# Interleaving layer 0's pooling branch with its input-norm pipeline, through steppable pipes

## The chip, the cores and the metric

The kernel runs on the 8 NeuronCores of one Trainium2 chip, one sequence of the batch on each core; no core talks to another. A core has TensorE (PE, matrix products; PEld is its weight load), VectorE (DVE), ScalarE (ACT), GpSimd (POOL) and SyncE (SP), each working through its own instruction queue in order, and 16 DMA engines fed from the queues of SP and POOL. The metric is the device time in microseconds of the slowest core.

## What is computed

One step of a 2-layer encoder trunk. Each core has 2048 prompt tokens and 64 sample tokens of width 1024. Cut to what the change touches:

```python
h = rmsnorm(x, pre_g) * (1.0 + scale) + shift          # scale, shift from silu(c) @ ada_w + ada_b
z = h @ w_in
a, g_a, u, v_b, g_b, q, k, v_c, g_c, z_lr, g_m = split_cols(z)
y_a, new_hist = pool_mixer(a, pool_hist, pos0, pool_w, pool_scale)   # trailing means, windows 2/4/8/16
y_a = y_a * silu(g_a)
# branches B (spatial gating) and C (gated linear attention) follow from the other columns of z
m = gm_a * (y_a @ w_oa) + gm_b * (y_b @ w_ob) + gm_c * (y_c @ w_oc)
x = x + gate * rmsnorm(m @ w_out, post_g)
```

`pool_mixer` takes 4 groups of 128 channels; group g has the trailing mean over 2, 4, 8 or 16 tokens minus the token itself, then a 128x128 product and a scale for each channel.

## The kernel before

The program is written out by Python loops; a small scheduler (`S.op`, `S.dma`) appends each instruction to its engine's queue in the order of the calls and puts in the semaphore waits that its reads and writes need. So the order of the calls is the order on each engine, and nothing is reordered later. Every operation is recorded through a helper, so the profile gives a helper's line: L430 a group of matmuls (`mm`), L439 several small groups, L446 transposes on PE, L451 an activation on ACT, L455, L459, L463 and L466 the DVE forms (tensor_tensor, tensor_scalar, scalar_tensor_tensor, copy), L93 a DMA.

Nearly all on-chip memory is one tensor, `arena`, cut by hand into regions: `hT` (the normalized, transposed tokens), `ycat` (the 16 channel groups of the three branches' outputs), `mT` (also used as scratch), constants, a weight region `WA`, a small scratch. `Mem.claim` gives a region to new owners and makes their first writers wait for the last users of the old ones. PSUM is 8 banks handed out in turn by `psum()`. Weights are queued in the order of their use; a chunk's DMAs are issued on POOL's queue when `close` of an earlier chunk makes room.

Layer 0 goes through these stages, in this order of calls:

1. `small_params` and `ada`: small constants, and the modulation from six weight chunks of `ada_w`.
2. The input norm, 17 tiles of up to 128 tokens (`TILES`), as a software pipeline of seven stages: `p0_ld` (a token tile's DMA on SP's queue, into one of 8 buffers `xt`), an empty one, `sq` (ACT, sum of squares), `sc` (DVE, one small scaling), `nrm` (ACT: Ln, Exp, and a scaled copy), `tp` (PE: eight 128x128 transposes), `md` (DVE: two passes over 128x1024 with scale and shift, into `hT`). `pipeline` calls the stages of one step last stage first, so step k holds md(k-6), tp(k-5), nrm(k-4), sc(k-3), sq(k-2), ld(k).
3. Phase A, the pooling branch, 20 items: 5 blocks (four of 512 tokens, one of 64) by 4 groups. `pA_s0` does two projections on PE (8 matmuls each: `a`, then its gate), a copy and a Silu on ACT, 1 to 4 shifted adds and a subtraction on DVE (in block 0 also a correction of the first 15 columns, and in the first three blocks a copy of the last 15 columns for the next). `pA_s1`, two steps later, does one matmul with `pool_w` and one gating product on DVE into `ycat`. A block's projections read the `hT` tiles of that block: four tiles for a block of 512.
4. Phase B (LayerNorm of `v_b` by tiles, then the gating by blocks), phase C (gated linear attention), the merge with the output projections, and the output stage, which for layer 0 is fused with the input norm of layer 1.

Layer 1 has no stage 1 or 2 of its own and starts with phase A.

```python
            for step in range(n + ns - 1):
                for si in order:
                    i = step - si
                    if 0 <= i < n:
                        stages[si](i)
```

Of the kernel before, what the change touches and what calls it, by code (L numbers as in the profile page):

```python
# [6 lines left out]
F32 = mybir.dt.float32  # L7
BF16 = mybir.dt.bfloat16
AF = mybir.ActivationFunctionType
ALU = mybir.AluOpType  # L10
# [187 lines left out]
def build_program():  # L198
# [49 lines left out]
    with ExitStack() as es:  # L248
# [222 lines left out]

        def pipeline(stages, n, filler=None, order=None):
            ns = len(stages)
            if order is None:
                order = list(reversed(range(ns)))
            for step in range(n + ns - 1):
                for si in order:
                    i = step - si
                    if 0 <= i < n:
                        stages[si](i)  # L480
                if filler is not None and step >= n - 1:
                    filler()
# [127 lines left out]
        for l in range(DEPTH):  # L610
# [5 lines left out]

            if l == 0:
# [4 lines left out]
                xt = [b0.alloc([128, 1024], F32, f"xt{i}") for i in range(8)]  # L622

                def p0_ld(t):
                    c0, R = TILES[t]
                    xa, xr = xt[t % 8]
                    S.dma("sp", xa[0:R, :], x_src[c0:c0 + R, :], [r_x1s[t], need(WQ[0]["ada"][3])[1]], [xr])
# [4 lines left out]
                pipeline([p0_ld, p0_nop] + p0_stages(0, b0, lambda t: xt[t % 8], b0, pool_xn=False), NTILE)  # L632

            Mem.claim(R_YC[0], R_YC[1], [r for rl in r_yc_t for r in rl])
            bA = Bump(arena, *R_MT)
            abuf = [bA.alloc([128, 15 + 512], F32, f"abuf{g}") for g in range(4)]
            tA = [bA.alloc([128, 15 + 512], F32, f"tA{i}") for i in range(3)]
            dT = [bA.alloc([128, 512], BF16, f"dT{i}") for i in range(4)]
            sga = [bA.alloc([128, 512], F32, f"sga{i}") for i in range(4)]
            fx, r_fx = bA.alloc([128, 16], F32, "fx")  # L640
            hrow, r_hrow = bA.alloc([16, 512], F32, "hrow")
            orow, r_orow = bA.alloc([16, 512], F32, "orow")
            wa_v, wa_r = need(WL["a"])
            wg_v, wg_r = need(WL["ga"])
            ctxA = {}

            def pA_s0(it):
                bi, g = divmod(it, 4)
                c0, W, tl = BLOCKS[bi]
                rh = [r_hT_t[t] for t in tl]  # L650
                if bi == 0 and g == 0:
                    for gg in range(4):
                        S.op("dve", lambda v, o=abuf[gg][0][:, 0:15]: v.memset(o, 0.0), [], [abuf[gg][1]])
                if bi == 4 and g == 0:
                    S.dma("sp", hrow[0:15, :], spool[l], [], [r_hrow])
                    pb, pr = psum()
                    transposes([(pb[:, gg * 16:gg * 16 + 15], hrow[0:15, gg * 128:(gg + 1) * 128], ident_f[0:15, 0:15])
                                for gg in range(4)], None, [r_hrow, r_identf], [pr])
                    for gg in range(4):
                        dve_copy(abuf[gg][0][:, 0:15], pb[:, gg * 16:gg * 16 + 15], [pr], [abuf[gg][1]])  # L660
                ab, ar = abuf[g]
                w = POOL_W[g]
                pa, par = psum()
                mm(pa[:, 0:W], [(wa_v[:, k, g * 128:(g + 1) * 128], hT[:, k, c0:c0 + W]) for k in range(8)],
                   [wa_r] + rh, [par])
# [24 lines left out]
                if bi < 3:  # L690
                    dve_copy(ab[:, 0:15], ab[:, W:W + 15], [ar], [ar])
# [493 lines left out]
```

## Time and profile before

| | us |
|---|---|
| timed runs | 2000.96 and 2174.84, median 2087.9 |
| profiled execution, device time | 2013.8 |
| its span on the slowest core (core 1) | 2012.2 |
| spans of the 8 cores in it | 1981.8 to 2012.2 |
| busy in that span: PE / DVE / ACT / POOL | 1735.3 / 932.7 / 751.4 / 199.1 |

The profile is of one execution and shows the slowest core. Times inside it are counted from the start of the span. "Busy" of an engine is the time in which it executed something; the idle time in brackets behind a timeline row is that of the engine just before the row, with what ended it. The granted clock of PE is given as a share of its full speed.

### The profile page before, as it was taken

The numbers are of one execution on the slowest core, as the hardware profiler recorded it, in microseconds if no ns is written. First come the engines' busy times: TensorE is split into PE (matmuls) and PEld (weight loads), VectorE is DVE, ScalarE is ACT, GpSimd is POOL, SyncE is SP. The second block draws the span as 40 slices with busy tenths as digits, with TensorE's granted clock in tenths as the row PEclk, the third lists the DMA queues.
The fourth block names the chain that finished last, engine by engine and source line by source line (L and its number), as shares of the span: only waits on it lengthen the run. The fifth ranks groups of instructions, "written<-read, shape, count | busy, mean of one in ns | idle before, by whom it ended". The sixth has DMA issues, their size and how long they took to land.

```text
span 2012.2 us, 32380 instructions; the slowest of 8 cores (1981.8 to 2012.2 us)
## 1 busy us (share of the span) xinstructions
PE 1735.3 (86%) x11052; PEld 938.9 (47%) x11052; DVE 932.7 (46%) x1749; ACT 751.4 (37%) x1651; POOL 199.1 (10%) x163
## 2 busy tenths in 40 slices
PE   2368899888876999999976899898988599999996
PEld 1134346666642444444433434566665244444443
DVE  1487632444443344443597853244444434434355
ACT  0552223555563222222484323344555432222233
POOL 2000400000000100000241040000000100000025
PEclk9579998888898999999996999897888699999998
DMA  9941112000035734204582030500000612420245
GB/s 148 225 75 19 21 29 43 1 1 1 1 53 106 99 45 53 32 1 64 132 251 49 2 43 4 79 7 1 1 1 4 102 22 32 53 32 1 42 147 199
DMA packets 103540, 111.81 MB, mean 56 GB/s; under 512 B 7690, under 2 KB 92298, under 8 KB 103376
## 3 DMA queue, kind: packets, MB, share of 16 engines
q0 software_dynamic: 84592, 61.19, 23.3%
q1 hardware_dynamic: 18788, 48.56, 7.2%
q8 instruction: 92, 1.51, 0.3%
q14 instruction: 68, 0.56, 0.1%
HBM read 151.13 MB, written 19.78 MB: 85 GB/s over the span
## 4 chain that ended last, share of the span: by engine, by line
PE 61%; DVE 15%; issue 9%; ACT 7%; DMA 6%; DVEq 1%; another core or an unknown queue 1%; POOL 0%; ACTq 0%; POOLq 0%; SPq 0%
PE bank L430 51%; PE bank L439 8%; DVE arena L463 6%; ACT arena L451 6%; DVE arena L455 5%; DVE arena L459 3%; DMA arena<-ada_w 2%; DMA arena<-w_in 2%; PE bank L446 2%; DVE arena L734 1%; DMA o_gla<-arena 1%; DVEq L135 1%; ACT L451 1%; DMA arena<-sgla 1%
## 5 line engine op out<-in xcount | busy, mean ns | idle before, releaser
L430 PE MATMUL bank<-arena 128*128 128x512 bf16 (+4 forms) x6956 | 1361.3, 356 | 76.2 <-DVE arena L455 33.4
L430 PEld LDWEIGHTS bank<-arena 128*128 128x128 bf16 (+3 forms) x6956 | 610.8, 100 | 783.1 <-issue 164.1
L451 ACT ACTIVATE arena<-bank 128x512 f32<-128x512 f32 (+6 forms) x888 | 460.3, 530 | 788.5 <-PE bank L430 419.3
L455 DVE TENSOR_TENSOR arena<-bank,arena 128x512 f32<-128x512 f32 (+5 forms) x396 | 262.2, 664 | 449.0 <-PE bank L430 380.5
L439 PE MATMUL bank<-arena 128*128 128x128 bf16 (+5 forms) x3328 | 330.8, 255 | 71.2 <-ACT arena L451 34.5
L463 DVE SCALAR_TENSOR_TENSOR arena<-bank,arena 128x256 bf16<-128x256 f32 (+6 forms) x414 | 231.4, 559 | 269.0 <-PE bank L439 174.6
L439 PEld LDWEIGHTS bank<-arena 128*128 128x128 bf16 (+3 forms) x3328 | 267.6, 118 | 133.1 <-issue 93.8
L451 ACT ACTIVATE arena<-arena 128x1 f32<-128x1 f32 (+5 forms) x409 | 200.2, 497 | 315.7 <-DVE arena L463 130.8
L455 DVE TENSOR_TENSOR arena<-arena 128x512 bf16<-128x512 f32 (+13 forms) x388 | 251.1, 647 | 95.0 <-ACT arena L451 65.1
L446 PE MATMUL bank<-arena 128*128 128x128 bf16 (+5 forms) x768 | 86.8, 270 | 120.1 <-ACT arena L451 55.2
L459 DVE TENSOR_SCALAR arena<-arena 128x256 f32<-128x256 f32 (+2 forms) x270 | 73.0, 272 | 143.8 <-ACT arena L451 125.9
L446 PEld LDWEIGHTS bank<-arena 128*128 128x128 bf16 (+5 forms) x768 | 65.5, 127 | 147.5 <-issue 142.2
L93 POOL DMA_DIRECT2D arena<-w_in x48 | 42.4, 884 | 782.2 <-PE bank L430 651.6
L1089 POOL TENSOR_TENSOR arena<-arena 128x1024 f32<-128x1024 f32 (+1 forms) x34 | 79.9, 2349 | 152.7 <-DVE arena L455 127.7
L451 ACT ACT_TABLE_LOAD x36 | 46.2, 1283 | 78.0 <-DVE arena L459 35.2
L455 DVE TENSOR_TENSOR arena<-arena,bank 128x512 bf16<-128x512 bf16 (+1 forms) x80 | 44.9, 590 | 49.1 <-ACT bank L451 49.1
L451 ACT ACTIVATE bank<-bank 128x512 f32<-128x512 f32 (+1 forms) x80 | 38.5, 509 | 70.1 <-PE bank L430 69.9
L751 POOL TENSOR_TENSOR arena<-arena 128x512 bf16<-128x512 f32 x32 | 40.5, 1266 | 57.6 <-DVE arena L459 47.6
L459 DVE TENSOR_SCALAR arena<-bank,arena 128x512 f32<-128x512 f32 (+1 forms) x34 | 27.5, 809 | 31.9 <-ACT arena L451 31.0
L93 POOL DMA_DIRECT2D arena<-ada_w x12 | 10.5, 889 | 320.6 <-PE bank L439 267.4
L451 ACT ACTIVATION_READ_ACCUMULATOR arena<-bank 128x1 f32 (+1 forms) x204 | 39.9, 196 | 0.0
L93 POOL DMA_DIRECT2D arena<-w_oa x8 | 6.1, 759 | 267.4 <-PE bank L439 266.9
(25 smaller groups left out, 93.6 us busy)
## 6 DMA issues: line engine op xcount, KB each, us to landing
arena<-w_in POOLq DMA_DIRECT2D x22, 1024.0 KB, 17.6
arena<-xin SPq DMA_DIRECT2D x32, 512.0 KB, 11.2
arena<-ada_w POOLq DMA_DIRECT2D x12, 1024.0 KB, 17.7
arena<-w_in POOLq DMA_DIRECT2D x24, 512.0 KB, 6.3
x1s<-arena SPq DMA_DIRECT2D x16, 512.0 KB, 12.4
arena<-x1s SPq DMA_DIRECT2D x16, 512.0 KB, 5.3
y<-arena SPq DMA_DIRECT2D x16, 512.0 KB, 3.3
arena<-w_oc POOLq DMA_DIRECT2D x8, 512.0 KB, 6.2
```

The source lines that it names most:

```text
L93: return e.dma_start(out=out, in_=in_, **kw)
L135: engine.wait_ge(sems[sem], val)
L430: ins = pe.matmul(out, lhsT=l, rhs=r, start=(i == 0), stop=(i == n - 1))
L439: ins = pe.matmul(out, lhsT=l, rhs=r, start=(i == 0), stop=(i == n - 1))
L446: ins = pe.transpose(out=out, in_=in_, identity=idn)
L451: S.op("act", lambda a, out=out, in_=in_, func=func, kw=kw: a.activation(out=out, in_=in_, func=func, **kw), reads, writes)
L455: S.op("dve", lambda v, o=out, a=in0, b=in1, op=op: v.tensor_tensor(out=o, in0=a, in1=b, op=op), reads, writes)
L459: v.tensor_scalar(out=o, in0=a, scalar1=s1, scalar2=s2, op0=op0, op1=op1), reads, writes)
L463: v.scalar_tensor_tensor(out=o, in0=a, scalar=s, in1=b, op0=op0, op1=op1), reads, writes)
L734: S.op("dve", lambda v, o=st_[0:R, 0:6], i=pvb[0:R, :]: v.bn_stats(out=o, in_=i), [pvr], [str_])
L751: g_.tensor_tensor(out=o, in0=a, in1=b, op=ALU.mult), [vr_, r_sgug], [r_vnb_t[t]])
L1089: g.tensor_tensor(out=o, in0=a, in1=b, op=ALU.add), [xr, tr], [xr])
```

## The change

Three things are done.

- `pipeline` becomes a class `Pipe` whose `step()` emits one step; `run()` steps to the end. What `pipeline` emits stays as it was.
- Phase A's set-up and stages go into `make_phaseA`, which returns its `Pipe` and a closing function. In layer 1 it is run as before. In layer 0 the norm is stepped, and after each of its steps up to two steps of phase A are emitted, as long as the next item's block has all its tiles behind it (`items_done` counts tiles whose `md` has been called).
- So that both can live at once, the norm's token buffers `xt` go from 8 to 7 (its buffers no longer reach into the region where phase A has its own), and the claim of `ycat` is split: groups 0 to 3 ahead of phase A, 4 to 7 ahead of phase B, 8 to 15 ahead of phase C.

The core of the diff (the body of `pA_s0` and `pA_s1` is only indented):

```diff
+        class Pipe:
...
+            def items_done(self):
+                return max(0, min(self.n, self.k - (self.ns - 1)))
...
+            def step(self):
+                if self.done():
+                    return False
+                for si in self.order:
+                    i = self.k - si
+                    if 0 <= i < self.n:
+                        self.stages[si](i)
+                if self.filler is not None and self.k >= self.n - 1:
+                    self.filler()
+                self.k += 1
+                return True
...
+            def make_phaseA():
+                Mem.claim(R_YC[0], R_YC[0] + 4 * NT * 2, [r for rl in r_yc_t[0:4] for r in rl])
+                bA = Bump(arena, *R_MT)
...
+                return Pipe([pA_s0, (lambda it: None), pA_s1], 20), finish_A
...
-                xt = [b0.alloc([128, 1024], F32, f"xt{i}") for i in range(8)]
+                xt = [b0.alloc([128, 1024], F32, f"xt{i}") for i in range(7)]
...
-                pipeline([p0_ld, p0_nop] + p0_stages(0, b0, lambda t: xt[t % 8], b0, pool_xn=False), NTILE)
-
-            Mem.claim(R_YC[0], R_YC[1], [r for rl in r_yc_t for r in rl])
...
-            pipeline([pA_s0, (lambda it: None), pA_s1], 20)
-            close(WL["a"])
-            close(WL["ga"])
+                P0 = Pipe([p0_ld, p0_nop] + p0_stages(0, b0, lambda t: xt[t % 7], b0, pool_xn=False), NTILE)
+                pipeA, finish_A = make_phaseA()
+                while P0.step():
+                    tdone = P0.items_done()
+                    for _ in range(2):
+                        nxt = pipeA.next_item()
+                        if nxt is None:
+                            break
+                        bi_ = nxt // 4
+                        if (4 * bi_ + 4 if bi_ < 4 else 17) > tdone:
+                            break
+                        pipeA.step()
+                pipeA.run()
+                finish_A()
+            else:
+                pipeA, finish_A = make_phaseA()
+                pipeA.run()
+                finish_A()
+
+            Mem.claim(R_YC[0] + 4 * NT * 2, R_YC[0] + 8 * NT * 2, [r for rl in r_yc_t[4:8] for r in rl])
...
+            Mem.claim(R_YC[0] + 8 * NT * 2, R_YC[1], [r for rl in r_yc_t[8:16] for r in rl])
```

How the instructions then stand on three engines. On PE, layer 0's norm and pooling branch: transposes are the `128x128` rows of L446 (eight a tile), projections and the `pool_w` products the `128x512` rows of L430 (34 are two items).

```order
-L446 MATMUL bank<-arena 128x128 x128
+L446 MATMUL bank<-arena 128x128 x40
+L430 MATMUL bank<-arena 128x512 x32
+L446 MATMUL bank<-arena 128x128 x8
+L430 MATMUL bank<-arena 128x512 x34
+L446 MATMUL bank<-arena 128x128 x24
+L430 MATMUL bank<-arena 128x512 x34
+L446 MATMUL bank<-arena 128x128 x8
+L430 MATMUL bank<-arena 128x512 x34
+L446 MATMUL bank<-arena 128x128 x24
```

The transposes of 16 tiles stood in one piece; now two items of block 0 follow tile 4's transposes, two more follow tile 5's, and so on with block 1 behind tiles 8 and 9.

On DVE, the place where the branch begins, before: the last rows of the norm (`128x8x64`, the half tile), the clearing of four history columns, and the first item's and the second item's rows (`128x526` is the first shifted add of an item).

```order
L455 TENSOR_TENSOR arena<-bank,arena 128x8x64
L455 TENSOR_TENSOR arena<-arena 128x8x64
L653 MEMSET arena 128x15 x4
L455 TENSOR_TENSOR arena<-arena 128x526
L463 SCALAR_TENSOR_TENSOR arena<-arena 128x512
L455 TENSOR_TENSOR arena<-arena 128x15 x2
L466 COPY arena<-arena 128x15
```

And of the change, DVE at the beginning of block 1: the second pass of tile 7's `md`, tile 10's `sc` (L459), then the gating product of an item of block 0 (`bank,arena 128x512`), the first item of block 1, another gating product, the second item, and the first pass of tile 8's `md`.

```order
L455 TENSOR_TENSOR arena<-arena 128x8x128
L459 TENSOR_SCALAR arena<-arena 128x1
L463 SCALAR_TENSOR_TENSOR arena<-bank,arena 128x512
L455 TENSOR_TENSOR arena<-arena 128x526
L463 SCALAR_TENSOR_TENSOR arena<-arena 128x512
L466 COPY arena<-arena 128x15
L463 SCALAR_TENSOR_TENSOR arena<-bank,arena 128x512
L455 TENSOR_TENSOR arena<-arena 128x526
L455 TENSOR_TENSOR arena<-arena 128x524
L463 SCALAR_TENSOR_TENSOR arena<-arena 128x512
L466 COPY arena<-arena 128x15
L455 TENSOR_TENSOR arena<-bank,arena 128x1024
```

Tile 8's `md` stood directly behind tile 7's and tile 10's `sc`; now the vector work of two items is between them.

On ACT, rows of the change around block 0: `128x1 x2` is Ln and Exp of a tile, `128x1024 x2` its scaled copy and the next tile's sum of squares, `bank 128x512 x4` copy and Silu of two items.

```order
L451 ACTIVATE arena<-arena 128x1024 x2
L451 ACTIVATE arena<-bank 128x512 x4
L451 ACTIVATE arena<-arena 128x1 x2
L451 ACTIVATE arena<-arena 128x1024 x2
L451 ACTIVATE arena<-bank 128x512 x4
L451 ACTIVATE arena<-arena 128x1 x2
```

Before, the norm's rows of all 17 tiles came first, and then one piece of 32 rows `bank 128x512` for the four blocks.

## Rows read from the trace of the kernel before

**Rows 1.** The page: busy time by engine, and the chain that ended last
```profile
PE 1735.3 (86%) x11052; PEld 938.9 (47%) x11052; DVE 932.7 (46%) x1749; ACT 751.4 (37%) x1651; POOL 199.1 (10%) x163
PE 61%; DVE 15%; issue 9%; ACT 7%; DMA 6%; DVEq 1%; another core or an unknown queue 1%; POOL 0%; ACTq 0%; POOLq 0%; SPq 0%
```
**Rows 2.** Windows: stretch, length, busy (count) by engine, granted clock, DMA share, GB/s
```profile
74.40:122.90 48.50, 16.71 (x137) 12.85 (x137) 39.94 (x49) 43.22 (x82) 0.00 (x0) 0.50 1.07 195
122.90:187.00 64.10, 61.29 (x293) 27.51 (x291) 53.12 (x97) 20.43 (x33) 0.00 (x0) 0.98 0.01 2
...
187.00:195.50 8.50, 3.53 (x61) 2.73 (x62) 6.30 (x25) 2.05 (x9) 0.87 (x1) 0.90 0.03 6
```
**Rows 3.** Timeline (start, duration, engine, what, [idle before]): norm tiles 3 and 4
```profile
87.61 1.23 DVE L455 TENSOR_TENSOR arena<-bank,arena 128x1024 f32<-128x1024 bf16 x1
...
88.94 1.23 DVE L455 TENSOR_TENSOR arena<-arena 128x1024 bf16<-128x1024 f32 x1
...
90.25 2.82 ACT L451 ACTIVATE arena<-arena 128x1 f32<-128x1 f32 x4
90.45 0.15 DVE L459 TENSOR_SCALAR arena<-arena 128x1 f32<-128x1 f32 x1 [0.28 <-ACT arena L451]
90.64 1.23 DVE L455 TENSOR_TENSOR arena<-bank,arena 128x1024 f32<-128x1024 bf16 x1
```
**Rows 4.** Windows, DVE alone: blocks 1, 2 and 3 of the branch
```profile
144.65:159.39 14.74, 12.99 (x24) 1.00 0.00 1
159.39:174.48 15.09, 12.99 (x24) 1.00 0.00 1
174.48:188.32 13.84, 12.18 (x19) 1.00 0.01 1
```
**Rows 5.** Timeline: end of block 0, a wait in block 1, phase B
```profile
143.98 0.75 DVE L463 SCALAR_TENSOR_TENSOR arena<-bank,arena 128x512 bf16<-128x512 f32 x1
...
150.59 2.32 DVE L455 TENSOR_TENSOR arena<-arena 128x526 f32<-128x526 f32 x3 [0.29 <-ACT arena L451]
...
195.68 32.08 PE L430 MATMUL bank<-arena 128*128 128x512 bf16 x136
```
**Rows 6.** Timeline: the branch's first two items
```profile
122.89 15.70 PE L430 MATMUL bank<-arena 128*128 128x512 bf16 x66
...
125.88 0.14 DVE L653 MEMSET arena<- 128x15 f32 x4
...
126.92 0.71 DVE L455 TENSOR_TENSOR arena<-arena 128x526 f32<-128x526 f32 x1 [0.90 <-ACT arena L451]
...
127.88 1.28 ACT L451 ACT_TABLE_LOAD   x1 [1.06 <-PE bank L430]
128.35 0.45 DVE L455 TENSOR_TENSOR arena<-arena 128x15 f32<-128x15 f32 x2
...
130.66 1.52 DVE L455 TENSOR_TENSOR arena<-arena 128x526 f32<-128x526 f32 x2 [1.58 <-ACT arena L451]
131.35 0.60 ACT L451 ACTIVATE arena<-bank 128x512 f32<-128x512 f32 x1 [0.80 <-PE bank L430]
...
133.81 0.18 DVE L466 COPY arena<-arena 128x15 f32<-128x15 f32 x1 [0.47 <-DVE arena L455]
```
**Rows 7.** Windows, PE alone: stretch, length, busy, granted clock, DMA share, GB/s
```profile
125.00:126.00 1.00, 1.00 (x5) 0.74 0.00 0
...
192.00:194.00 2.00, 0.56 (x14) 0.95 0.05 8
...
200.00:201.00 1.00, 1.00 (x5) 0.69 1.20 208
```
**Rows 8.** DMA: second branch weight from issue to landing; all token loads
```profile
39.62 0.87 POOL L93 DMA_DIRECT2D arena<-w_in  x1 [0.79 <-PE bank L430]
...
arena<-w_in POOLq DMA_DIRECT2D x1, 1024.0 KB, 46.0
...
DMA to landing us min/median/max: 8.2/10.1/13.3
```

## What I predict, and why

> **What bounds the kernel now.** I read the page first. TensorE (PE) is busy 86% of the span and carries 61% of the chain that ended last; VectorE (DVE) carries 15% [rows 1]. That is an average over stages, and the change touches one short stage: the input norm of layer 0 (17 token tiles) and the pooling branch behind it. So next come the busy times of that stretch [rows 2]. From 74.4 to 122.9 us the norm runs: ACT is busy 43.2 of 48.5 us, DVE 39.9, PE only 16.7, at the half clock of 0.50. From 122.9 to 187 the branch runs: PE is busy 61.3 of 64.1, DVE 53.1, ACT 20.4. The tail (the 64-token block) ends at about 195.5. The reader is to see that PE and ACT trade places, but DVE is loaded in both halves: 39.9 + 53.1 + 6.3 = 99.3 us of the 121.1 us. An overlap can fill holes of PE and ACT as it likes; it cannot end before DVE's work does, so all that is to be had is DVE's idle time, 121.1 - 99.3 = 21.8 us. Some 4 us of this are the fill before the first tile, and short gaps between dependent vector instructions stay in any order.
>
> The timeline then gives the pace of each half. In the norm a tile takes DVE 87.61 to 90.27 when nothing is waited for (two passes and the scalar row: 2.66 us), and ACT 2.82 us (Ln, Exp, Copy, Square); the 90.45 row shows DVE waiting 0.28 us for ACT [rows 3]. So ACT sets the norm's pace and DVE is 0.16 us a tile behind it. In the branch a block of four items takes 14.74, 15.09 and 13.84 us with DVE busy 12.99, 12.99 and 12.18 [rows 4]; in the first of these the one recorded idle piece of any size is 0.29 us [rows 5], so the block without waits is about 14.45. The branch is as much DVE's as PE's.
>
> **The change, part by part.** Nothing is removed from or added to PE, DVE, POOL or the DMA queues; instructions change place. Call T the moment at which PE starts a block's first projection, which needs the last of that block's four normalized tiles. What follows T is on record, since the branch starts once before [rows 6]: T = 122.89; DVE's first add, right behind ACT's copy of the first projection, at 126.92, T + 4.03; then the Silu's table load of 1.28 us; the second item's first add at 130.66, T + 7.77, after 1.58 us of idle DVE; the second Silu ends at 131.95, T + 9.06; the second item's vector work ends at 133.99, T + 11.1.
>
> *The starts.* Before, this happens once, and while PE fills its first bank DVE still has two norm tiles to do, so it idles 0.90 us only. After, it happens four times, once a block, and the block's own last norm tile is what PE waits for; the next norm tile stands on DVE behind both items. DVE is in order, so it idles.
> - Block 0: tile 3 is done at 88.94 + 1.23 = 90.17 and PE's transposes of tile 4 about 0.3 us later, so T is 90.5. DVE is free at 90.6 and has its first add at 94.5: 3.9 us of idle against 0.90. Cost **+3.0**. (The hole of 1.58 us is in both.)
> - Blocks 1 to 3: two gating products left over from the block before (0.67 us from start to start, 143.98 to 144.65 [rows 4, 5]) fall into the two holes. First hole 4.03 - 0.67 = 3.4. The first item here is 0.5 us shorter (no correction of the first 15 columns, 0.45 [rows 6]), so the second hole is 2.1 - 0.67 = 1.5. Sum 4.9 a block. Before, these blocks idled 0.3, 0.6 (the second is 0.35 longer at the same busy time) and, I take it, as much in the third: about 0.5. Cost 4.4 x 3 = **+13.2**.
>
> *The norm's pace.* Between the starts DVE has work in its queue and sets the pace itself, at 2.66 instead of 2.82. The 12 full tiles from tile 4 on and the half one take 90.64 to 125.88 = 35.2 now [rows 3, 6]; at DVE's pace 12 x 2.66 + 1.5 = 33.4. Gain **-1.8**.
>
> *ACT's tables.* Silu on the one side and Ln/Exp on the other ask for different tables. Before, the stretch has two loads. After, Silu and Ln alternate for six pairs of items: twelve more, 12 x 1.28 = 15.4 us on ACT, which is busy 65.7 of the 121 us (43.2 + 20.4 + 2.1). I cost them at nothing, because DVE covers them: after a pair's second Silu (T + 9.06) ACT needs 1.28 + 2.82 for load and norm step and 0.60 for the next copy, T + 13.8; DVE, from T + 11.1 (10.6 in blocks 1 to 3), needs 2.66 + 0.67 and comes to the next add at T + 14.4 (13.9). The cover is 0.1 to 0.6 us thick. Without it each load is paid. By this case's own row a load is 1.28 us. The Trainium skill (ScalarE: Activation LUTs, "Table sets: the hidden batching unit") says to batch activations by table set and not by function, which speaks against this change; its section on what a load costs adds a drain, 2.66 us a switch; by that figure twelve would be an estimated 32 us of ACT and, were they all on the path, the sum 2060. No row here shows such a drain.
>
> *PE's clock.* It stays at 0.50 through the norm, rises 2 to 3 us into the branch's stream, holds, fell between 192 and 194, after a tail in which PE was mostly idle, and rose again at 200, 5 us into the next stage's stream, which begins at 195.68 [rows 5, 7]. Between two bursts of the new order PE has only transposes for about 14 us, so I let each block start at half clock, as T did. If all four rose as late as at 200, the second projection would come about 1.1 us later: +4.5 in all. If the clock never fell, the first projection would take 1.7 us less: -7. The own range takes in both.
>
> *The smaller edits.* One load buffer less (7 for 8): tile 7's load is issued when tile 0 is normalized (about 78) instead of in the first burst, and is wanted by ACT at about 92; loads take 8.2 to 13.3 us to land [rows 8]. Nothing, with 0.7 us to spare at worst. The weights of the branch are now wanted at 90 instead of 123: the second of the two is issued at 39.62 and lands 46.0 us later, at 85.6 [rows 8], wanted at T + 3.3 = 94. Nothing. The output region is claimed in three parts; its users have finished long before in either order. The branch's own transfers (its history in and out) belong to the last items and stay behind all token loads on SP's queue; POOL's queue issues what it did, at the same closings of chunks.
>
> **Sum.** 3.0 + 13.2 - 1.8 = +14.4. Placed on the clock: block 0's vector work ends at 114, three tiles more give T = 122; 4.9 + 14.45 + 4 x 2.66 = 30 a block gives T = 152 and 182 for blocks 2 and 3; 182 + 4.9 + about 13.3 + 1.5 (half tile) + the tail of 7.4 (188.3 to 195.7, [rows 5]) = 209, against 195.7: +13.4. I take +14. Behind the branch PE is the bound and all transfers wait for chunks to be closed, so it passes through undiminished: 2013.8 + 14 = **2028**. The profiled execution is 0.6% above the shorter of the two timed runs (2000.96, which would become 2015) and 3.5% under their median of 2087.9; I forecast for executions like the profiled one.
>
> **Rivals.**
> - *The overlap pays* (faster). DVE's holes at the four starts close and its old ones go: of the 21.8 us, 4 of fill and some 3 in the tail remain, so at best -15: 1999. For it speaks that PE idles 32 of 48.5 us in the norm. The Trainium skill (Perfetto Trace Analysis, "Optimization Strategy") names interleaving regimes of different bounding engines as a gain; here rows 2 show DVE near its limit in both. It decides where a start costs DVE less than (3.0 + 13.2 - 14.4) / 4, about 0.5 us more than before, and even at full clock it costs over 2. Chance 0.10.
> - *Table loads on the path.* The thin cover above fails and the loads of each pair are paid: +15.4 on top, 2043. Chance 0.12.
> - *PE stays at half clock in the bursts.* Each group of eight matmuls then takes 3.4 us: the second item's add moves from T + 7.8 to T + 11.0, the third item's waits 2.6 and the fourth's 3.2: +9 a block, +36: 2064. Against it: 2 to 3 us of stream were enough at 125. Chance 0.07.
> - *No net change*: starts cost half of what I say and the faster pace pays the rest, 2014. Chance 0.06.
>
> **Numbers.** The forecast has 0.65, own range 2021 to 2036 (2013.8 + 14 - 7, and 2013.8 + 14 + 4.5 with 4 more for small waits). The range reaches down past the case of no net change to 2003, just above the shorter timed run, since two executions of one kernel lie 0.6% apart, and up to 2045, past the table case; the half clock and the best overlap are left out, with 0.17. About 2% (40 us) is what a measurement of this kernel can tell from no change: only the half-clock rival passes it: slower 0.06, faster 0.02, within 0.92.
>
> **What the new profile would show.** Right: four pieces of idle DVE of 3 to 4 us, each ended by ACT's copy of a block's first projection, and four shorter ones behind; 14 loads of tables where 2 were; DVE busy about 99 us in a stretch that ends near 209; PE's clock at 0.50 at each start; block 1 starting near 122. Wrong: a DVE without such pieces (overlap pays); DVE idle before third items, ended by ACT (tables); bursts of matmuls wholly at 0.50; or a shift that later stages swallow.

## The result, and the profile after

The change makes the kernel 0.8% slower: the time after is 1.0076 times the time before, 95% interval 1.0054 to 1.0099, from 12 executions after, with a mean of 2015.4 us, and 7 before, with a mean of 2000.1 us, measured side by side. That is +15.2 us, interval +10.8 to +19.8. (The medians over all executions, 2015.8 us after and 2003.15 us before, and the 2087.9 us shown for the kernel before also count disturbed executions, in which the cores of one die ran at a lower clock; no ratio here counts them.) The profiled execution of the changed kernel took 2016.95 us; its slowest core is core 5, with a span of 2015.0 us.

The page of the changed kernel, busy time by engine:

```profile
PE 1738.8 (86%) x11052; PEld 938.0 (47%) x11052; DVE 932.3 (46%) x1749; ACT 766.0 (38%) x1663; POOL 199.0 (10%) x163
```

Beside [rows 1], DVE has the same 1749 instructions and nearly the same busy time; ACT has 12 instructions and 14.6 us more. They are table loads (ACT loading another set of function tables); no other work was added. The stretches that answer to [rows 2] (the last one ends where phase B begins; columns as there):

```profile
74.40:122.90 48.50, 29.71 (x149) 14.71 (x149) 34.62 (x60) 33.63 (x58) 0.00 (x0) 0.69 1.01 195
122.90:187.00 64.10, 41.60 (x213) 19.82 (x212) 46.94 (x68) 38.56 (x58) 0.00 (x0) 0.84 0.00 1
187.00:209.00 22.00, 14.62 (x123) 8.30 (x122) 16.62 (x40) 5.44 (x15) 0.87 (x1) 0.87 0.01 3
```

PE and ACT are now busy side by side, as the change means them to be. But DVE, which was busy 39.94 and 53.12 us in the first two stretches, is now busy 34.62 and 46.94 and needs until 209.

To compare kernels I measure the **stage** on each core: from the norm's first pass over tile 0 on DVE to the first statistics row of phase B (BATCH_NORM_STATS2). Median and range of the 8 cores: before 120.1 us (119.5 to 121.1), after 137.0 us (136.2 to 138.2). So the stage alone has +16.9 us, which covers the whole difference in time, as far as its interval tells. DVE's busy time in the stage is 98.9 us of 120.2 before (core 1) and 98.1 us of 138.2 after (core 5): its idle time goes from 21.3 to 40.1 us. The view of DVE's waits over the stage (waiting line, what it waited for: us in total, times, longest), first the kernel before, then after:

```profile
DVE arena L455 <- ACT arena L451: 4.3, 7, 1.6
```

```profile
DVE arena L455 <- ACT arena L451: 25.6, 14, 4.1
```

One kind of wait has grown by 21.3 us: a shifted add that waits for ACT's copy of a projection. The timeline of DVE in the changed kernel has these pieces, three a block, here those of blocks 0 and 1 and the first ones of blocks 2 and 3 (the third of block 0 is 0.17):

```profile
90.16 0.71 DVE L455 TENSOR_TENSOR arena<-arena 128x526 f32<-128x526 f32 x1 [4.08 <-ACT arena L451]
94.32 1.51 DVE L455 TENSOR_TENSOR arena<-arena 128x526 f32<-128x526 f32 x2 [2.01 <-ACT arena L451]
...
121.85 0.71 DVE L455 TENSOR_TENSOR arena<-arena 128x526 f32<-128x526 f32 x1 [3.79 <-ACT arena L451]
...
125.72 1.52 DVE L455 TENSOR_TENSOR arena<-arena 128x526 f32<-128x526 f32 x2 [1.39 <-ACT arena L451]
...
132.48 2.32 DVE L455 TENSOR_TENSOR arena<-arena 128x526 f32<-128x526 f32 x3 [0.99 <-ACT arena L451]
...
152.95 0.71 DVE L455 TENSOR_TENSOR arena<-arena 128x526 f32<-128x526 f32 x1 [3.79 <-ACT arena L451]
...
183.78 0.71 DVE L455 TENSOR_TENSOR arena<-arena 128x526 f32<-128x526 f32 x1 [3.77 <-ACT arena L451]
```

Block 2 goes on with 1.20 and 0.99, block 3 with 1.50 and 1.37. Against the first branch item of before, which waited 0.90 [rows 6], each block's first item now finds DVE idle for about 3.8 us; the second waits again, and so does the third, which the prediction did not have.

The starts of the blocks on PE, and of phase B:

```profile
85.74 9.46 PE L430 MATMUL bank<-arena 128*128 128x512 bf16 x32
...
117.49 9.16 PE L430 MATMUL bank<-arena 128*128 128x512 bf16 x33 [1.84 <-DVE arena L459]
...
148.59 8.97 PE L430 MATMUL bank<-arena 128*128 128x512 bf16 x33 [1.84 <-DVE arena L459]
...
179.49 9.10 PE L430 MATMUL bank<-arena 128*128 128x512 bf16 x34 [2.16 <-DVE arena L455]
...
209.06 16.17 PE L430 MATMUL bank<-arena 128*128 128x512 bf16 x64
```

From start to start blocks 0 to 2 take 31.75, 31.1 and 30.9 us; the last block with the tail takes 29.6.

### The profile page after: what moved, and what is told of

It is laid out like the page before. It is cut to its first block, busy times and chain, and to the rows that moved or that the text cites. A ratio compares the mean times of both kernels' runs of the same rounds, so it can differ in the third digit from the quotient of the medians.

```text
span 2015.0 us, 32316 instructions; the slowest of 8 cores (1986.9 to 2015.0 us)
## 1 busy us (share of the span) xinstructions
PE 1738.8 (86%) x11052; PEld 938.0 (47%) x11052; DVE 932.3 (46%) x1749; ACT 766.0 (38%) x1663; POOL 199.0 (10%) x163
## 4 chain that ended last, share of the span: by engine, by line
PE 62%; DVE 15%; issue 9%; ACT 7%; DMA 4%; DVEq 1%; another core or an unknown queue 0%; ACTq 0%; POOL 0%; POOLq 0%; SPq 0%
PE bank L430 51%; PE bank L439 8%; DVE arena L463 7%; ACT arena L451 6%; DVE arena L455 5%; DVE arena L459 3%; DMA arena<-ada_w 2%; PE bank L446 2%; DMA arena<-w_in 1%; DVE arena L782 1%; ACT L451 1%; DVEq L135 1%; DMA o_gla<-arena 1%; DMA arena<-sgla 0%
## 5 line engine op out<-in xcount | busy, mean ns | idle before, releaser
L430 PE MATMUL bank<-arena 128*128 128x512 bf16 (+4 forms) x6956 | 1370.8, 358 | 82.0 <-DVE arena L455 41.8
L430 PEld LDWEIGHTS bank<-arena 128*128 128x128 bf16 (+3 forms) x6956 | 612.5, 101 | 794.2 <-issue 180.9
L439 PE MATMUL bank<-arena 128*128 128x128 bf16 (+5 forms) x3328 | 329.4, 254 | 65.9 <-ACT arena L451 30.4
L446 PE MATMUL bank<-arena 128*128 128x128 bf16 (+5 forms) x768 | 83.4, 262 | 119.1 <-ACT arena L451 41.8
L459 DVE TENSOR_SCALAR arena<-arena 128x256 f32<-128x256 f32 (+2 forms) x270 | 72.7, 271 | 138.4 <-ACT arena L451 120.4
L446 PEld LDWEIGHTS bank<-arena 128*128 128x128 bf16 (+5 forms) x768 | 63.5, 124 | 146.2 <-issue 139.3
L459 DVE TENSOR_SCALAR arena<-bank,arena 128x512 f32<-128x512 f32 (+1 forms) x34 | 27.5, 809 | 31.8 <-ACT arena L451 30.9
```

What stands on the lines that cost most here:

```text
L430: ins = pe.matmul(out, lhsT=l, rhs=r, start=(i == 0), stop=(i == n - 1))
L439: ins = pe.matmul(out, lhsT=l, rhs=r, start=(i == 0), stop=(i == n - 1))
L446: ins = pe.transpose(out=out, in_=in_, identity=idn)
L459: v.tensor_scalar(out=o, in0=a, scalar1=s1, scalar2=s2, op0=op0, op1=op1), reads, writes)
```

## Experiments

The theory: the loss is DVE's idle time at the block starts. DVE executes in order; a block's first projections wait for the block's own last norm tile, and what DVE could do meanwhile (the next norm tile) stands in its queue behind the items. Rivals: the twelve added table loads; PE's half clock; a shared resource that the two pipes fight over. Where a kernel has a ratio, it is to the kernel before, side by side; without one there is a single execution, which can lie 10 us off, and only the stage is read.

```
kernel           stage, us (8 cores)       time / time before
before           120.1 (119.5-121.1)
after            137.0 (136.2-138.2)       1.0076 [1.0054, 1.0099]
e1_serial        119.9 (119.6-120.8)       0.9978 [0.9959, 0.9996]
e2_copygate      137.9 (136.1-138.7)       1.0070 [1.0050, 1.0090]
e3_tilelater     132.4 (132.2-133.2)       1.0053 [1.0031, 1.0076]
e4_split         138.1 (136.7-139.5)       1.0065 [1.0036, 1.0093]
e5_banks         135.9 (134.0-136.6)       1.0068 [1.0038, 1.0098]
e6_pairs         127.1 (126.1-127.9)       1.0040 [1.0018, 1.0061]
e7_warm          131.8 (131.1-135.5)       1.0053 [1.0029, 1.0078]
e8_pairs_light   118.8 (117.5-119.6)
e9_serial_light  112.2 (111.8-113.0)
e10_hist         123.3 (122.2-124.2)
e11_pool         120.8 (120.1-121.3)       0.9992 [0.9966, 1.0018]
e12_pool_copyg.  118.1 (117.3-119.4)
```

**The order alone.** Everything of the change stays (7 buffers, split claims, `make_phaseA`), but the norm runs to its end first:

```diff
-                while P0.step():
...
-                        pipeA.step()
+                P0.run()
                 pipeA.run()
```

> The change with the interleaving alone taken back: Pipe, make_phaseA, 7 token buffers and the split claims stay, but the norm is stepped to its end before the branch begins. Stage = from the first pass over tile 0 on DVE to the first BatchNorm row of phase B, median of the 8 cores: 120.1 us before, 137.0 with the change. Theory (the loss is DVE's wait at the start of each block, and comes from the order alone): stage 120, time within 0.2% of before. Rival (one token buffer less, or the split claims, cost something): stage above 122.

The stage is 119.9, that of before, and DVE's waits for ACT are back to 5.9 us:

```profile
DVE arena L455 <- ACT arena L451: 5.9, 7, 2.2
```

So the whole loss comes from the interleaving; buffers, claims and early weights cost nothing. (That this kernel measures 0.2% under before at the same stage is not explained.)

**The table loads.** Layer 0's Silu becomes a copy, and the loads in the stage are gone:

```diff
-                    act(sg_[:, 0:W], pg[:, 0:W], AF.Silu, [pgr], [sgr])
+                    act(sg_[:, 0:W], pg[:, 0:W], AF.Silu if l else AF.Copy, [pgr], [sgr])
```

> The changed kernel with layer 0's gate activation Silu replaced by a plain copy, so that ACT needs no other table inside the interleaved stretch (the gate's values are left out; the number and sizes of activations stay). Theory (table loads are mostly covered by DVE, and show only where a load stands ahead of the second or third item's copy): stage 131 to 134, 3 to 6 us under the change's 137.0. Rival (table loads are on the path): twelve loads of 1.28 us go, stage 122 or less.

Expected 131 to 134 by the theory that I held then (loads part of the second and third holes), at most 122 by the rival: both missed. The stage stays at 137.9, and the holes are the same to 0.01 us in most places; DVE's waits in this kernel, the total, a first and a third item:

```profile
DVE arena L455 <- ACT arena L451: 25.2, 13, 4.1
```

```profile
122.43 0.71 DVE L455 TENSOR_TENSOR arena<-arena 128x526 f32<-128x526 f32 x1 [3.79 <-ACT arena L451]
...
133.06 2.32 DVE L455 TENSOR_TENSOR arena<-arena 128x526 f32<-128x526 f32 x3 [0.99 <-ACT arena L451]
```

In this order the loads are wholly covered. What the second and the third item wait for is PE's projection (without the loads ACT itself waits for PE ahead of both copies); ACT merely passes it on.

**A block one tile later.** The first projection no longer waits for the tile just normalized:

```diff
-                        if (4 * bi_ + 4 if bi_ < 4 else 17) > tdone:
+                        if (4 * bi_ + 4 if bi_ < 4 else 17) > tdone - 1:
```

> The changed kernel with a block released one tile later (its four tiles and one more must be done). Then DVE has a norm tile of 2.66 us in its queue ahead of the first item while PE fills the first bank. Theory: the first hole of blocks 1 and 2 falls from 3.8 to about 1.2, that of block 3 to about 2.3 (the half tile), block 0's stays since there PE's next transposes wait for ACT: stage about 130, 7 us under the change. Rival (tables, or PE at half clock, set the time): stage 137, no change.

The stage falls by 4.6 us to 132.4, near the expected 130. In block 1 the first hole all but closes (before the edit 3.79), but the second stays and the third grows:

```profile
120.49 0.71 DVE L455 TENSOR_TENSOR arena<-arena 128x526 f32<-128x526 f32 x1 [0.76 <-ACT arena L451]
...
124.16 1.52 DVE L455 TENSOR_TENSOR arena<-arena 128x526 f32<-128x526 f32 x2 [1.19 <-ACT arena L451]
...
132.15 2.32 DVE L455 TENSOR_TENSOR arena<-arena 128x526 f32<-128x526 f32 x3 [2.22 <-ACT arena L451]
```

The freshness of the last tile is one part; block 0, which has no other work to put in, still waits 3.68.

**DVE's part of an item later.** An item's adds and its subtraction (`pA_s0b`) go two branch steps behind its projections, the product one step behind the adds:

```diff
+                def pA_s0b(it):
...
+                if l == 0:
+                    return Pipe([pA_s0, (lambda it: None), pA_s0b, pA_s1], 20), finish_A
```

> The changed kernel with layer 0's branch step split: projections, copy and Silu stay where they are, an item's DVE work is called two branch steps later, so that DVE always has norm tiles or the previous pair's adds in its queue while PE fills the next pair's banks. Theory (DVE's holes at the starts are the loss): the holes of 3.8 and 1.2 to 2.0 us go at all four starts, DVE runs nearly without waits, stage 114 to 119, which is 1 to 6 us under before; time 0 to 0.3% under before. Rival (table loads on the path): stage stays above 130. Rival (PE's half clock): stage above 125.

A miss: expected 114 to 119, measured 138.1. The adds no longer wait for ACT (0.7 us in all), but the gating products now wait for PE. The total over the stage, and the largest one:

```profile
DVE arena L463 <- PE bank L430: 20.6, 16, 6.5
```

```profile
102.66 0.75 DVE L463 SCALAR_TENSOR_TENSOR arena<-bank,arena 128x512 bf16<-128x512 f32 x1 [6.48 <-PE bank L430]
```

The small `pool_w` product that a gating product needs stands on PE behind the projections of the next items. The stall had only changed its place: moving one stage between two in-order engines trades a wait on one for a wait on the other.

**The banks.** In the changed kernel the second hole on PE in block 1 is this (norm tile 8's first pass on DVE reads a PSUM bank; the third item's `pool_w` product and projections stand behind it on PE; the third item's add, at 132.48 above, comes after them):

```profile
128.22 1.22 DVE L455 TENSOR_TENSOR arena<-bank,arena 128x1024 f32<-128x1024 bf16 x1
...
129.58 6.63 PE L430 MATMUL bank<-arena 128*128 128x512 bf16 x30 [2.49 <-DVE arena L455]
```

PE starts 0.14 us after the pass has ended: the bank that comes next in turn is the norm's. The edit gives the transposes two banks of their own:

```diff
-                pb, pr = psum(hold=True)
+                pb, pr = psum(acc=True) if own else psum(hold=True)
...
+                nrot[0] = 6
                 while P0.step():
```

> The changed kernel with two PSUM banks kept for the norm's transposes alone, and the other six handed out in turn to the branch. In the changed kernel's trace the third item of a block waits about 1 us on DVE (0.99, 0.99, 1.37) because PE's next product takes the bank that the norm's first pass is still reading. Theory (this wait is a bank's, and was missing from the predicted sum): these three waits go, the first and second holes stay, stage 133 to 135 against 137.0. Rival (the third item waits for ACT's queue, not for a bank): no change, 137.

The stage falls by 1.1 us to 135.9, a little less than expected. The third item's wait goes from 0.99 to 0.63 in blocks 1 and 2 and vanishes in block 3 (1.37 before); the first holes stay:

```profile
132.75 2.32 DVE L455 TENSOR_TENSOR arena<-arena 128x526 f32<-128x526 f32 x3 [0.63 <-ACT arena L451]
```

What is left is ACT's own queue. Behind the second item's gate ACT goes through a table load, a norm tile and the third item's copy without a wait, and the copy ends at 132.65:

```profile
128.00 1.28 ACT L451 ACT_TABLE_LOAD   x1
...
132.08 0.57 ACT L451 ACTIVATE arena<-bank 128x512 f32<-128x512 f32 x1
```

PE had begun that item's products at 127.57, and the load is longer than the 0.63 us, so here it is on the path. In the changed kernel the bank hid this: there the same copy waits for PE, but only 0.26 us longer than for ACT's queue. (This is read from the rows; no run of this order takes out both the bank and the loads.)

**PE's clock.** To the kernel with its own banks, eight matmuls whose product is never read are added in each norm step that has no branch step, from tile 5 on:

```diff
+                    if tdone > 4 and pipeA.next_item() is not None and (
+                            4 * (pipeA.next_item() // 4) + 4) > tdone:
...
+                        mm(pw[:, 0:512], [(wa_k[:, k, 0:128], hT[:, k, 0:512]) for k in range(8)],
+                           [wa_kr] + r_hT_t[0:4], [pwr])
```

> The two banks as in e5, and in the norm-only steps between two bursts eight extra 128x512 matmuls on PE each step (their product is not used), so that PE's clock does not fall. Theory (the first hole is 3.3 us of PE at half clock and 0.6 of ACT): the granted clock is 1.0 at the starts of blocks 1 to 3, the first hole falls from 3.8 to 2.1 there, stage 4 to 5 us under e5. Rival (the clock does not matter at the starts, DVE waits for the copy in ACT's queue): stage as e5.

This is the clearest of the experiments, since the cores of one execution split. On cores 0, 2, 4, 5 and 6 the granted clock held at the starts of blocks 1 and 2; on 1, 3 and 7 it fell. Core 0, DVE's first item of block 1 and PE's window ahead of it:

```profile
120.10 0.71 DVE L455 TENSOR_TENSOR arena<-arena 128x526 f32<-128x526 f32 x1 [2.11 <-ACT arena L451]
```

```profile
118.00:120.00 2.00, 2.00 (x11) 1.00 0.73 182
```

And core 7:

```profile
122.45 0.71 DVE L455 TENSOR_TENSOR arena<-arena 128x526 f32<-128x526 f32 x1 [3.61 <-ACT arena L451]
```

```profile
120.00:122.00 2.00, 2.00 (x6) 0.53 0.26 73
```

Eleven matmuls in two microseconds against six. The first hole of block 1 is 2.10 or 2.11 on the five cores and 3.6 to 3.8 on the three, that of block 2 2.11 against 3.4 to 3.6. At the start of block 3 the clock fell on the five as well (0.56 to 0.64 while DVE waited), and there the hole is 3.0 on core 0 and 3.7 to 3.8 on the others:

```profile
178.66 0.71 DVE L455 TENSOR_TENSOR arena<-arena 128x526 f32<-128x526 f32 x1 [3.02 <-ACT arena L451]
```

The stage is 131.1 to 132.2 against 135.4 to 135.5. So half clock at two starts is worth 3 to 4 us of the 17; the expectation, 1.00 at three starts, held at two of them, on five cores. In the changed kernel the clock is low at every start, as in these windows on PE:

```profile
117.50:119.50 2.00, 2.00 (x5) 0.50 0.65 185
...
148.60:150.60 2.00, 2.00 (x5) 0.50 0.03 8
```

**Everything at once.** Own banks, the branch in pairs of items, a pair's adds one step behind its projections, and its `pool_w` products one more step later, ahead of the next projections on PE:

```diff
+                    return Pipe([two(pA_s0), two(pA_s0b), two(pA_s1)], 10), finish_A
...
-                    for _ in range(2):
+                    for _ in range(1):
```

> The banks as above, and the branch stepped in pairs of items with three steps: both items' projections, copies and Silus; one pair later their adds on DVE; one pair after that both pool products and both gating products, which stand ahead of the next pair's projections on PE. So every product of PE that DVE waits for is ordered at least one norm tile ahead of it. Theory (the holes at the block starts are the loss): from block 1 on no DVE wait of more than 1 us at a start, block 0 keeps 2 to 3 us; a cycle of four tiles and four items takes 25 (DVE's own work) to 27 us (ACT's work of 21.2 and its waits) instead of 31; stage 116 to 124, time within 0.3% of before, 0.5 to 0.9% under the change. Rival (PE at half clock or the tables set the pace): stage above 130.

127.1, short of the 116 to 124 expected. From block 1 on there are no holes of more than 1 us at the starts, and a block takes 25.4 us on PE instead of 31. But block 0 still stalls, and the end has a new wait: a transpose on PE waits for the history's load, which SP issues only there, and DVE waits for the transpose.

```profile
91.27 0.71 DVE L455 TENSOR_TENSOR arena<-arena 128x526 f32<-128x526 f32 x1 [1.42 <-ACT arena L451]
95.38 1.52 DVE L455 TENSOR_TENSOR arena<-arena 128x526 f32<-128x526 f32 x2 [1.97 <-ACT arena L451]
...
104.23 1.22 DVE L455 TENSOR_TENSOR arena<-bank,arena 128x1024 f32<-128x1024 bf16 x1 [2.84 <-PE bank L446]
...
192.74 0.57 PE L446 MATMUL bank<-arena 15*128 15x15 f32 x4 [3.51 <-DMA arena<-spool]
...
193.48 0.44 DVE L466 COPY arena<-bank 128x15 f32<-128x15 f32 x4 [4.17 <-PE bank L446]
```

Loading the history ahead of the norm (`hist_ld()` is called before the pipes start) takes that away:

> e6 with the sample's 15 history rows loaded ahead of the norm instead of at the branch's last block. In e6's trace DVE waits 4.2 us there, for that load, which SP issues only behind the output of the prompt's last rows. Theory (e6's long drain is partly this load): that wait falls under 0.7 us, stage 123 to 124 against 127.1. Rival (the drain is paced by PE's and DVE's products in turn): stage 126 or more.

123.3, as expected; 0.62 us of the wait is left.

**Is DVE the reason that there is nothing to gain?** All windows of layer 0 are set to 2, so that six adds of a block fall away, in the paired order and in the serial one:

```diff
-                    w = POOL_W[g]
+                    w = POOL_W[g] if l else 2
```

> e6 (branch in pairs, DVE's products ordered ahead) with layer 0's windows all set to 2, so that each item has one shifted add instead of 1, 2, 3 or 4 (six adds of 0.70 us a block are left out). Theory (in both halves DVE is the bound, so an overlap has almost no room; with less DVE work it has): a cycle of four tiles and four items falls from 25.4 to 21 or 22 us, where ACT's work of 21.2 takes over; stage 112 to 117 against 127.1. Rival (DVE is not what bounds the interleaved stretch): stage 125 or more.

> e1 (the change without its interleaving) with the same six adds a block left out. Theory: with the norm ahead of the branch, PE's four items of 3.67 us each (14.7 a block) bound the branch anyway; only the first block and the tail gain; stage 116 to 119 against 119.9. Then interleaving beats the serial order by some 3 us with light DVE work, where it loses 7 with the full. Rival (DVE bounds the serial branch outright): stage 105 or less.

Both missed. The paired order comes to 118.8 (from 127.1), the serial one to 112.2 (from 119.9): lightening DVE gives the serial order as much, and it stays ahead by 6.6 us. That overlap pays as soon as DVE has room is refuted for this paired order; with DVE busy only 19.27 us, a block still takes 24.6 (the counts are PE, its weight load, DVE, ACT and POOL):

```profile
110.60:135.16 24.56, 19.06 (x102) 9.52 (x101) 19.27 (x33) 20.09 (x33) 0.00 (x0) 0.85 0.34 79
```

**Adds on GpSimd.** The real computation again: each item's first shifted add moves to POOL (1.06 to 1.63 us there), on top of the early history load.

```diff
+                        S.op("pool", lambda e, o=pt[g][0][:, 1:15 + W], a=ab[:, 1:15 + W], b=ab[:, 0:14 + W]:
+                             e.tensor_tensor(out=o, in0=a, in1=b, op=ALU.add), [ar], [pt[g][1]])
```

> e10 with the first shifted add of each item of blocks 0 to 3 moved from DVE to POOL, which is idle in this stretch (16 adds over 128x526; the row of POOL's nearest add, 128x512 in the next stage, has 1.27 us; on DVE one takes 0.70). Theory (DVE bounds the interleaved stretch): a cycle falls from 25.4 to 22 or 23, stage 113 to 117 against 123 of e10 and 120.1 before; time 0.2 to 0.4% under before. Rival (POOL's adds slow DVE's, or ACT is already the bound): stage 121 or more.

120.8 where 113 to 117 was expected: the stage of before, and no difference in time that can be measured (0.9992, interval 0.9966 to 1.0018). A block takes 25.0 us. Part of what was taken off DVE came back: beside an add on GpSimd a row of DVE can take about twice its time. The same subtraction, first alone, then beside one:

```profile
121.46 0.68 DVE L463 SCALAR_TENSOR_TENSOR arena<-arena 128x512 bf16<-128x512 f32 x1
...
122.69 1.29 POOL L693 TENSOR_TENSOR arena<-arena 128x526 f32<-128x526 f32 x1 [5.29 <-ACT arena L451]
123.24 1.29 DVE L463 SCALAR_TENSOR_TENSOR arena<-arena 128x512 bf16<-128x512 f32 x1 [0.18 <-DVE arena L455]
```

Sixteen adds of 0.70 us are 11.2 us, but DVE's busy time in the stage fell only from 97.8 to 93.0. On this core ten of its rows are longer than in the kernel before this step, all ten beside an add on GpSimd, by 6.25 us together. So the rival that GpSimd's adds slow DVE holds for about half of what was moved. I took ACT's loop with its four table loads to be what bounds the rest, and removed them:

> The kernel with the first adds on GpSimd, with layer 0's Silu replaced by a copy, so that Ln, Exp and the branch's activations need no table changes in this stretch (layer 0's gate values are then not silu(g); only the time is read). Theory: once DVE is relieved, ACT's loop of a block bounds the interleaved order, four norm tiles at 2.8, eight evictions at 0.6, four table loads at 1.28 and what it waits for PE at a start. Without the loads the loop is 5.1 us shorter, until DVE takes over at about 22: a block's cycle on PE goes from 25.0 to 22 or 23, the stage (first norm pass on DVE to the first row of phase B) from 120.8 to 111 to 115, block 0 included. Rival: something else bounds it by now (PE at half clock in the bursts, or DVE still), and the loads are as covered as they were in the changed kernel: cycle 24.5 or more, stage 119 or more.

The stage comes to 118.1, just under the rival's 119 and well above the theory's 111 to 115. Of the 2.6 us 2.1 were won by the start of block 1 (medians of the cores); the two cycles behind it shortened by 0.2 and 0.6. DVE's gating pairs at the starts of blocks 1 and 2, first with the table loads, then without:

```profile
108.39 1.41 DVE L463 SCALAR_TENSOR_TENSOR arena<-bank,arena 128x512 bf16<-128x512 f32 x2 [0.51 <-PE bank L430]
...
133.43 1.41 DVE L463 SCALAR_TENSOR_TENSOR arena<-bank,arena 128x512 bf16<-128x512 f32 x2 [0.37 <-PE bank L430]
```

```profile
110.77 1.41 DVE L463 SCALAR_TENSOR_TENSOR arena<-bank,arena 128x512 bf16<-128x512 f32 x2 [0.51 <-PE bank L430]
...
136.03 1.40 DVE L463 SCALAR_TENSOR_TENSOR arena<-bank,arena 128x512 bf16<-128x512 f32 x2
```

25.0 and 25.3 us on these two cores. The time that ACT won it spends waiting; the windows of that block on PE show who is full (DVE is the third count, ACT the fourth), again first with the loads, then without (the second window runs on to the next block's projections and is 0.9 us longer than a cycle):

```profile
107.64:132.68 25.04, 19.50 (x103) 9.64 (x102) 22.29 (x35) 20.16 (x33) 4.84 (x4) 0.84 0.43 91
```

```profile
110.02:136.20 26.18, 20.37 (x105) 9.65 (x104) 23.75 (x37) 17.12 (x32) 4.82 (x4) 0.83 0.55 101
```

With the loads DVE is busy 22.3 of 25.0 us, its waits in that block add up to 1.0 us, and the rest is gaps of under 0.15 us. So the theory of ACT's loop falls for these cycles; DVE's own row of instructions sets them once more, and 2.0 of its 22.3 us are the lengthening beside GpSimd. Without that a block would take an estimated 23 us, the 22 or 23 that was expected; no run shows it. In the order before, four norm tiles and a block take 4 x 2.82 + 14.74 = 26.0 us [rows 3, 4]: some 1 to 2 us a cycle is all that the best order found gains, and block 0 and the last block, where there is little to overlap with, take it back.

## Why the prediction was right, and where it was not

**The bound was read rightly.** That DVE is loaded in both halves and its idle 21.8 us the most that any overlap could win was step one; no version with all of DVE's work came near it. The best of these, with the history loaded early, left DVE idle for 25.6 us of its stage (123.4 less 97.8 busy, core 5), the kernel before for 21.3.

**The starts** were the right mechanism, and the two holes of each were nearly the right size: forecast 3.9 and 1.58 in block 0, measured 4.08 and 2.01; forecast 3.4 and 1.5 (sum 4.9) in the others, measured sums of 5.18, 4.99 and 5.27.

**The term that was mis-sized** is the sum of a block: it had no term for the third item. Its wait of 0.99, 0.99 and 1.37 makes 3.35 us. The cost of a block was therefore 6.0 to 6.6 us of holes, not 4.9; cycles of 31.75, 31.1 and 30.9 came where 31.5, 30 and 30 stood, and 29.6 for the last block with the tail where 27 did. From block 0's start to phase B that is 123.3 instead of 118.5 us. The prediction costed banks nowhere; and it would have read a wait ahead of a third item, ended by ACT, as the table loads. For the changed kernel that reading was wrong: without loads the wait is the same 0.99. With own banks it falls to 0.63 or nothing, and for the 0.63 the reading is right. With 4.8 us more the sum placed on the clock, +13.4, would have been +18.2; the two profiled cores differ by 18.0 (120.2 and 138.2). That phase B begins at 209.06, where the forecast has 209, is luck: on this core the norm's first pass on DVE begins at 74.63, on the one before at 79.22.

**The table loads** were rightly costed at nothing in this order, and their cover rightly called thin: where the bank no longer held the third item back, a load came through. In the stage there are 13 instead of 1:

```profile
L451 ACT ACT_TABLE_LOAD x13 | 16.7, 1283 | 7.8 <-PE bank L430 7.6
```

They cost 16.7 us of ACT and no measurable time. In these rows a load that has its work ready begins where the activation ahead of it ends (126.75 + 0.60, load at 127.36), and the next activation begins at its end (128.66):

```profile
126.75 0.60 ACT L451 ACTIVATE arena<-bank 128x512 f32<-128x512 f32 x1 [1.13 <-PE bank L430]
...
127.36 1.28 ACT L451 ACT_TABLE_LOAD   x1
...
128.66 2.77 ACT L451 ACTIVATE arena<-arena 128x1 f32<-128x1 f32 x4
```

The drain that the Trainium skill (ScalarE: Activation LUTs, "What ACT_TABLE_LOAD costs") adds to each switch, 2.66 us in all, does not appear in them; the measurement decides.

**The clock** was placed rightly: 0.50 at every start on the profiled core, and a first hole of 2.11 instead of 3.8 where it held, 1.7 us less, which is the 1.7 that the prediction worked out. Held at two starts it gave back 3 to 4 us.

**The norm's pace** (-1.8) can't be seen by itself: ACT now waits for DVE's small scaling rows behind an item's adds (6.7 us in all, 3.2 the longest), so the gain, if there, is inside the cycles above.

**The smaller edits** cost nothing, as said; the serial order with all of them in it has the stage of before.

**The step that failed is the level that the sum starts from.** The prediction put its +14 us on 2013.8, the one profiled execution. The seven executions of before that the ratio rests on lie between 1994.6 and 2004.2 us, with a mean of 2000.1, so 2013.8 was 13.7 us high, nearly as much as the change itself; the slowest core alone made it (spans from 1981.8 to 2012.2). From 2000.1 the same sum gives 2014.1, and the changed kernel's mean is 2015.4. The prediction gave the other base in passing (2000.96, "which would become 2015") and did not choose it. Nor did it say plainly that the table's 2087.9 was no level to compare with: beside it 2028 reads as a fall of 60 us, where the kernel became 15 us slower. The median of 2015.8 lies under the own range of 2021 to 2036, and inside the stated one only because that was carried down to 2003 for the difference between executions. And that +15.2 is so near to +14 is in part luck: the stage grew by 16.9, and the interval of +10.8 to +19.8 holds the forecast sum and the mended one alike.

**The rivals.** The overlap does not pay: the Trainium skill's advice (Perfetto Trace Analysis, "Optimization Strategy") that interleaving regimes with different bounding engines may help did not carry here, where DVE is near full in both; the stage grew by 16.9 us. Paid table loads (2043) and bursts wholly at half clock (2064) did not come. "No net change" did not come either, by the interval.

**What stays open:** what holds the first block's holes in the paired order, what sets the 24.6 us cycle with the light branch (ACT is the fullest there, 20.1 us), how far the GpSimd adds would help if they did not slow DVE, and why the serial order of the changed kernel is 0.2% under the kernel before.

## What to carry to other kernels

Before two stages are interleaved, add up each engine's busy time over both: where one engine that executes in order is near full in either, only its idle time can be won, here 21 of 120 us. Then follow the first item of each burst through all engines and ask what stands behind it in each queue; here every burst cost 6.0 to 6.6 us of DVE's time, and moving one stage later only moved the wait to another engine. When work goes to a helper engine, check that the rows of the engine that it relieves keep their length. Set a forecast of a small change against several executions, not against the profiled one: here that difference was as large as the effect.

## What the runs showed of the hardware

Eight cores that execute the same program can be granted different clocks at the same place: with the added matmuls five cores had 1.00 while DVE waited for block 1 and three had 0.58 to 0.62, within one execution, which made a natural experiment. Thirteen table loads of 1.28 us each, 16.7 us of an engine, cost no time in the changed kernel (137.0 us with them, 137.9 without). A PSUM bank handed out in turn to two pipes couples them: a matmul of the branch waited 2.49 us for a norm pass with which it shares no data. And adds on GpSimd lengthened the DVE rows beside them, a subtraction over 128x512 from 0.68 to 1.29 us.
